# The state-space decay differences: one plain fp32 product, or a rounded part and a remainder through two one-pass products

## The chip, the cores and the metric

The kernel runs on one core of one Trainium2 chip. The metric is device microseconds of one execution; lower is better. Three runs of the kernel before took 1929.56, 1930.58 and 1933.42 us, median 1930.58 us.

## The reference

One layer of a hybrid encoder on an input of 512 rows by 1024 columns: a SwiGLU feed-forward (inner width 2816), a mixer, a second feed-forward, and root-mean-square norms around them. The mixer runs three branches on the same normed input, gates each with a sigmoid and sums them: gated linear attention (4 heads), a state-space branch (Mamba-2; 8 groups of 4 heads) and softmax attention (16 heads). What bears on this case is the state-space branch. For each group of heads, in chunks of 64 rows:

```
cum   = cumsum(dt * a)                       # within the chunk
decay = exp(where(t >= s, cum[t] - cum[s], -inf))
cb    = C_chunk @ B_chunk.T
y     = (cb * decay) @ (x * dt)  +  (C_chunk @ state) * exp(cum)
state = exp(cum[-1]) * state + B_chunk.T @ (x * dt * exp(cum[-1] - cum))
```

The difference cum[t] - cum[s] is a sum of dt * a over the rows after s up to t. The kernel forms it for all pairs at once as a matrix product: a 0/1 matrix that says "row after s" times the values dt * a, masked so that row r counts for column t only where r <= t.

## The kernel before, in words

All weights come through 297 slabs of 128 by 1024 fp32 (`RAW`, a ring of 3). For each slab ScalarE casts a rounded copy `WH` (the type fp32r, which TensorE multiplies in fewer passes) and VectorE subtracts it from the original to get the remainder `WL` (`lo`, L1396). Activations are split in the same way (`UH`, `UL`). A big product is then 24 matmuls of 512 columns per slab (`fm`, L511): rounded by rounded, rounded by remainder, remainder by rounded.

Work is ordered by hand: each engine has its own program, and semaphores tie them. The state-space stage is a loop of seven rounds (`project` on TensorE, `ssm_round` on ScalarE and VectorE, `ssm` on GpSimd). A round projects the inputs of the next group, p, while the group before it, called inner, goes through its small products. At the end of round p VectorE runs `evict_lo` (L1660), then `group_scalars(p)`: it copies the group's scalars from `SC` to `gsc` (L1539) and writes the masked values dt * a to `M` (L1543); then comes `lo(n + 8)`, and, already in the next round, `conv_consts` (`gconv`, for which ScalarE's `conv_begin` waits, L1077), the convolution taps (L1560), `lo(n + 3)`, and `ssm_x` (`XDT` L1599, `XTE` L1601). TensorE, after the first slab product of that next round, does `ssm_turn` (transposes L653 and L656; then the difference product L662, `after_s` by `M`, plain fp32, two halves of 512 columns), a second slab product, and `ssm_cb_u` (L668; then L674 and L679, which take `XTE`). ScalarE takes the exponential of the differences into `M` (L1104). GpSimd has one large operation per group, `XD` times the skip weight (L401), which waits for `XTE`, and a power of four columns (L403). Group 0 is prepared ahead of the loop, and the small products of group 7 run behind it, beside the first merge products.

GpSimd also builds the constants at the start (`N_CONSTS` counts them; SyncE's load of `wgk` and other engines wait for the count), and computes dt and dt * a ahead of the loop in `dt_softplus`, a chain of dependent steps counted by `dt_pool`.

Of the kernel before, what the change touches and what calls it, by code (L numbers as in the profile page):

```python
# [22 lines left out]
P = 128  # L23
# [54 lines left out]
class At:  # L78
# [27 lines left out]
    def read(self):  # L106
# [11 lines left out]
        "att_p": 4, "att_pt_a": 4, "att_hi": 2,  # L118
    },
    "vector": {  # L120
        "conv_const": 1, "group_const": 1, "group_norm": 1, "da_masked": 1, "xdt_ready": 1, "xte_ready": 1, "cb_masked": 1,
        "m_ready": 1, "conv_done": 4, "ssm_chain": 13, "ssm_y": 4, "ssm_var": 1, "ssm_scaled": 4, "ssm_lo": 2,
        "gla_t": 2, "gla_qh": 1, "gla_qt": 1, "gla_kh": 1, "gla_a_masked": 1, "gla_chain": 7, "gla_var": 1,
        "gla_o_ready": 4, "gla_lo": 2,
        "att_scored": 16, "att_neg": 4, "att_recip": 4, "att_pt_b": 8, "att_o": 4, "att_lo": 2,
    },
    "gpsimd": {"xd_ready": 1, "ssm_rstd": 1, "gla_rstd": 1},
    "tensor": {
        "xb_turned": 1, "seg_done": 1, "cb_done": 1, "u_done": 2, "intra_done": 1, "inter_done": 1,
        "ssm_turned": 1,  # L130
# [12 lines left out]
def last(name, r):  # L143

    return PER[name] * (r + 1) + PER[name] if not isinstance(r, int) or r >= 0 else PER[name]


def build(nc, a, out):

    ctx = ExitStack()  # L150
    with ctx:
        def sb(name, shape, dt=F32, stack=None):
            return (stack or ctx).enter_context(nc.sbuf_tensor(name, shape, dt))
# [17 lines left out]
        LR = sb("LR", [LR_ROWS, T], F32R)  # L171
        var4 = sb("var4", [P, TT])
        rstd4 = sb("rstd4", [P, TT])
        SC = sb("SC", [P, 24, HS])
        gconv = sb("gconv", [P, 20])
        ggrp = sb("ggrp", [P, 6])
        gsc = sb("gsc", [P, 24, HPG])
        minus_a = sb("minus_a", [P, HS])
        ut = sb("ut", [P, 3, T])
        gate_th = ut  # L180
        wgk_raw = ut[0:LR_ROWS, 2, :]
        WGK = sb("WGK", [LR_ROWS, 512], F32R)
# [29 lines left out]
        XTE = sb("XTE", [P, TT, 256], F32, w)  # L212
        XD = sb("XD", [P, TT, 256], F32, w)
        BK = sb("BK", [P, TT, P], F32, w)
        M = sb("M", [P, TT, HPG, CH], F32, w)
        CBM = sb("CBM", [P, TT, CH], F32, w)
        SS = sb("SS", [P, NCH, 256], F32, w)
# [1 line left out]
        Y = sb("Y", [P, TT, 256], F32, w)  # L219
        ssm_dump = sb("ssm_dump", [P, 256], F32, w)  # L220
        ss4 = sb("ss4", [P, TT], F32, w)
        w.close()
        r.close()

# [88 lines left out]
        def inc(ins, name):  # L313
            return ins.then_inc(sems[name], 1)
# [9 lines left out]
        def bc(ap, n):  # L324

            return ap.unsqueeze(len(ap.shape)).to_broadcast(list(ap.shape) + [n])
# [37 lines left out]
        def _(pool):  # L364
# [4 lines left out]
            def link(ins):  # L369

                step[0] += 1
                ins.then_inc(consts, 1)
                pool.wait_ge(consts, step[0])
# [7 lines left out]
            link(nc.gpsimd.affine_select(out=after_s[:], in_=ones[:], compare_op=ALU.is_gt, fill=0.0, base=0,  # L381
                                         pattern=[[-1, P]], channel_multiplier=1))
            link(nc.gpsimd.memset(after_s[CH:P, 0:CH], 0.0))
            link(nc.gpsimd.affine_select(out=upto_t[:], in_=ones[:], compare_op=ALU.is_ge, fill=0.0, base=0,
                                         pattern=[[1, P]], channel_multiplier=-1))
            link(nc.gpsimd.memset(upto_t[0:CH, CH:P], 0.0))
# [4 lines left out]
            def norm(k):  # L391
                pool.wait_ge(norm_var, k + 1)
                nc.gpsimd.tensor_tensor(rstd4[:], var4[:], minus_half[:], ALU.pow).then_inc(norm_rstd, 1)

            def ssm(g):

                pool.wait_ge(sems["xte_ready"], after("xte_ready", g))
                pool.wait_ge(sems["group_norm"], after("group_norm", g))
                d = ggrp[:, 2:6].unsqueeze(1).unsqueeze(3).to_broadcast([P, TT, HPG, CH])
                x4 = XD[:].rearrange("p j (r c) -> p j r c", r=HPG)  # L400
                inc(nc.gpsimd.tensor_tensor(x4, x4, d, ALU.mult), "xd_ready")  # L401
                pool.wait_ge(sems["ssm_var"], after("ssm_var", g))
                inc(nc.gpsimd.tensor_tensor(rstd4[:], var4[:], minus_half[:], ALU.pow), "ssm_rstd")  # L403
# [16 lines left out]
            def dt_softplus():  # L420


                step = [0]

                def link(ins):
                    step[0] += 1
                    ins.then_inc(dt_pool, 1)
                    pool.wait_ge(dt_pool, step[0])

                g = nc.gpsimd  # L430
                v, low, e, s, z2, z = (dtw[:, k, :] for k in range(6))
                dt = SC[:, 4:8, :].rearrange("p j h -> p (j h)")
                pool.wait_ge(dt_act, 1)
                pool.wait_ge(dt_dve, 4)
                link(g.tensor_tensor(z, e, z, ALU.mult))
                link(g.tensor_tensor(z2, z, z, ALU.mult))
                link(g.tensor_scalar(s, z2, 1.0 / 17, 1.0 / 15, ALU.mult, ALU.add))
                for odd in (13, 11, 9, 7, 5, 3):
                    link(g.tensor_tensor(s, s, z2, ALU.mult))
                    link(g.tensor_scalar(s, s, 1.0 / odd, None, ALU.add))  # L440
                link(g.tensor_tensor(s, s, z2, ALU.mult))
                link(g.tensor_scalar(s, s, 2.0, 2.0, ALU.mult, ALU.add))
                link(g.tensor_tensor(s, s, z, ALU.mult))
                link(g.tensor_scalar(low, v, 0.0, None, ALU.max))
                link(g.tensor_tensor(dt, s, low, ALU.add))
                pool.wait_ge(dt_act, 2)
                link(g.tensor_scalar(s, dt, -1.0, None, ALU.mult))
                link(g.tensor_tensor(SC[:, 0:4, :], s.rearrange("p (j h) -> p j h", h=HS), over_tiles(minus_a[:]),
                                     ALU.mult))
                assert step[0] == DA_READY, step  # L450


            for m in range(POOL_SQUARES):
# [21 lines left out]
                                        ALU.subtract).then_inc(ul_ready, 1)  # L475
            dt_softplus()
            with pool.Fori(0, NG) as i:
                ssm(i)

            pool.wait_ge(sems["ssm_lo"], last("ssm_lo", NG - 1))  # L480
# [17 lines left out]
        def _(pe):  # L498
# [148 lines left out]
            def ssm_turn(g):  # L647
                pe.wait_ge(sems["conv_done"], last("conv_done", g))
                pe.wait_ge(sems["ssm_lo"], last("ssm_lo", g - 1))
                pe.wait_ge(sems["cb_masked"], last("cb_masked", g - 1))  # L650
                for j in range(TT):
                    for f in range(2):
                        nc.tensor.transpose(I01[:, j * 256 + f * P:j * 256 + (f + 1) * P],  # L653
                                            XT[:, f, j * P:(j + 1) * P], ident[:])
                for j in range(TT):
                    ins = nc.tensor.transpose(I2[:, j * P:(j + 1) * P], BT[:, j * P:(j + 1) * P], ident[:])  # L656
                inc(ins, "xb_turned")
                pe.wait_ge(sems["da_masked"], last("da_masked", g))
                pe.wait_ge(sems["ssm_y"], after("ssm_y", g - 1, 0))
                rhs = M[:].rearrange("p j r t -> p (j r t)")  # L660
                for s in range(2):
                    ins = mm(I34[:, s * T:(s + 1) * T], after_s[:], rhs[:, s * T:(s + 1) * T], start=True, stop=True)  # L662
                inc(ins, "seg_done")

            def ssm_cb_u(g):
# [713 lines left out]
        def _(dve):  # L1379
# [114 lines left out]
            def dt_to_end():  # L1494
                dve.wait_ge(dt_act, 6)
                te = SC[:, 8:12, :].rearrange("p j h -> p (j h)")
                V.tensor_tensor(te, te, SC[:, 4:8, :].rearrange("p j h -> p (j h)"), ALU.mult).then_inc(dt_dve, 1)

                V.memset(SS[:, 0, :], 0.0).then_inc(dt_dve, 1)
                dve.wait_ge(dt_dve, 6)  # L1500
# [36 lines left out]
            def group_scalars(g):  # L1537

                inc(V.tensor_copy(gsc[:], SC[:, :, bass.ds(HPG * g, HPG)]), "group_const")  # L1539
                dve.wait_ge(sems["group_const"], after("group_const", g))  # L1540
                dve.wait_ge(sems["intra_done"], last("intra_done", g - 1))
                da = gsc[:, 0:4, :].rearrange("p j r -> p (j r)")
                inc(V.tensor_tensor(M[:].rearrange("p j r t -> p (j r) t"), bc(da, CH),  # L1543
                                    causal[:].unsqueeze(1).to_broadcast([P, TT * HPG, CH]), ALU.mult), "da_masked")

            def group_norm(g):

# [158 lines left out]
            def ssm_first():  # L1706

                n, wn = At(N_SSM), At(W_SSM)
                dt_logits()
                conv_silu(0, 0)  # L1710
                conv_taps(0, 1, n + 1, wn + 1)
                dt_reciprocal()
                conv_taps(0, 2, n + 2, wn + 2)
                lo(n + 5)
                conv_silu(0, 1)
                conv_silu(0, 2)
                conv_taps(0, 3, n + 3, wn + 3)
                lo(n + 6)
                conv_silu(0, 3)
                dve.wait_ge(lr_split, 1)  # L1720
                V.tensor_tensor(LR[64:LR_ROWS, :], dtv[64:LR_ROWS, :], LR[64:LR_ROWS, :].bitcast(F32),
                                ALU.subtract).then_inc(lr_ready, 1)
                dt_to_end()
                group_scalars(0)
                z_silu(0, wn + 4)
                lo(n + 7)
                lo(n + 8)
# [228 lines left out]
                                       ALU.mult, ALU.mult).then_inc(out_ready, 1)  # L1956


N_CONSTS = 11
DT_ABS, DA_READY = 2, 22  # L1960
POOL_SQUARES = 4
GK_EVICTED = 2 * HG
P_OFF = {3: 0, 2: 512, 0: 896, 1: 1024}
# [114 lines left out]
```

## Time and profile before

| what | value |
|---|---|
| median of 3 runs | 1930.58 us (1929.56 to 1933.42) |
| profiled execution, first to last instruction (span) | 1927.9 us; its own whole time is not listed apart from the runs |
| TensorE (PE) busy | 1890.9 us, 98% |
| VectorE (DVE) busy | 949.6 us, 49% |
| ScalarE (ACT) busy | 608.4 us, 32% |
| GpSimd (POOL) busy | 131.9 us, 7% |
| granted TensorE clock, mean | 0.994 of full speed |

The span is the time between the first and the last recorded instruction. PE counts matmuls, PEld the weight loads ahead of them. An engine's busy share says nothing of where its work is late; that is read from the order of instructions in time, where a line gives the start, the length, the engine, the source line and the operation, and in square brackets how long the engine sat idle before it and what it waited for.

### The profile page before, as it was taken

Reading aid. Unit: us, or ns where it says so; the run is one execution under the profiler, and the core shown is the slowest. Engines: PE = TensorE matmul, PEld = TensorE weight load, DVE = VectorE, ACT = ScalarE, POOL = GpSimd, SP = SyncE. Lnnn points to the kernel's source line nnn. Section 1 sums busy time; section 2 is a strip of 40 time slices with the busy share of each in tenths; the row PEclk is TensorE's granted clock in tenths of the full one; section 3 lists DMA queues with packets and bytes.
Section 4 is the critical chain, followed back from the end, with each engine's and each line's share of the span. In section 5 each row is a group of like instructions: output and inputs, shape, how many; then the busy total and the mean of one; then the engine's idle time right before and its main releaser. Section 6 shows DMA issues by size and latency. Waiting matters only on the chain.

```text
span 1927.9 us, 26675 instructions
## 1 busy us (share of the span) xinstructions
PE 1890.9 (98%) x10076; PEld 1549.9 (80%) x10076; DVE 949.6 (49%) x1320; ACT 608.4 (32%) x942; POOL 131.9 (7%) x126
## 2 busy tenths in 40 slices
PE   7999999989999999999999999999999999999997
PEld 5888888868888887788878788887888888888885
DVE  6444433377888888524333434334433544444333
ACT  4222223333444433422222333323322332222221
POOL 4111100050000010000000000000000011111000
PEclk9999999989999999999999999999999999999998
DMA  4222232211222221222222212212222223222321
GB/s 158 98 97 92 95 108 98 98 66 66 65 75 73 70 76 66 69 101 81 77 66 66 98 65 72 74 59 66 88 98 98 93 93 98 98 93 94 108 98 65
DMA packets 47355, 164.95 MB, mean 86 GB/s; under 512 B 5520, under 2 KB 6672, under 8 KB 47296
## 3 DMA queue, kind: packets, MB, share of 16 engines
q1 hardware_dynamic: 43584, 158.10, 24.2%
q10 hardware_dynamic: 3712, 6.03, 1.0%
q8 instruction: 41, 0.67, 0.1%
q14 instruction: 18, 0.15, 0.0%
HBM read 162.01 MB, written 2.10 MB: 85 GB/s over the span
## 4 chain that ended last, share of the span: by engine, by line
PE 75%; issue 19%; DVE 3%; POOL 1%; ACT 1%; DMA 0%; POOLq 0%; ACTq 0%; SPq 0%; DVEq 0%
PE G L511 35%; PE G L562 12%; PE I L511 8%; PE G L527 6%; PE I L871 2%; PE I L900 2%; POOL hid L413 1%; PE I L849 1%; PE I L848 1%; PE I L688 1%; PE I L888 1%; PE I L705 1%; PE I L696 1%; PE I L662 1%; PE G L745 1%
## 5 line engine op out<-in xcount | busy, mean ns | idle before, releaser
L1396 DVE TENSOR_TENSOR WL<-RAW,WH 128x1024 fp32r<-128x1024 f32 x297 | 375.2, 1267 | 332.0 <-ACT WH L993 324.0
L993 ACT CAST WH<-RAW 128x1024 fp32r<-128x1024 f32 x297 | 308.8, 1045 | 232.3 <-PE I L511 131.9
L511 PE MATMUL G<-UH,WH 128*128 128x512 f32 x1136 | 287.4, 395 | 0.0
L511 PE MATMUL G<-UL,WH 128*128 128x512 f32 x1136 | 280.7, 389 | 0.0
L511 PE MATMUL G<-UH,WL 128*128 128x512 f32 x1136 | 280.5, 389 | 0.0
L511 PEld LDWEIGHTS G<-UH,WH 128*128 128x128 f32 x1136 | 211.5, 188 | 50.9 <-issue 7.8
L511 PEld LDWEIGHTS G<-UL,WH 128*128 128x128 f32 x1136 | 213.2, 188 | 44.7
L511 PEld LDWEIGHTS G<-UH,WL 128*128 128x128 f32 x1136 | 213.2, 188 | 44.3
L562 PE MATMUL G<-WH,UH 128*128 128x256 f32 x640 | 93.3, 289 | 5.4 <-DVE WL L1396 5.4
L562 PEld LDWEIGHTS G<-WH,UH 128*128 128x128 f32 x640 | 83.6, 194 | 9.4 <-issue 8.4
L562 PE MATMUL G<-WL,UH 128*128 128x256 f32 x640 | 91.0, 285 | 0.0
L562 PE MATMUL G<-WH,UL 128*128 128x256 f32 x640 | 90.7, 285 | 0.0
L511 PE MATMUL I<-HL,WH 128*128 128x512 f32 x352 | 89.9, 395 | 0.0
L511 PE MATMUL I<-HH,WL 128*128 128x512 f32 x352 | 89.9, 395 | 0.0
L511 PE MATMUL I<-HH,WH 128*128 128x512 f32 x352 | 89.9, 395 | 0.0
L413 POOL TENSOR_TENSOR hid<-hid,rms 128x512 f32<-128x512 f32 x44 | 56.8, 1290 | 398.3 <-ACT hid L1027 398.3
L562 PEld LDWEIGHTS G<-WH,UL 128*128 128x128 f32 x640 | 83.3, 194 | 0.0
L562 PEld LDWEIGHTS G<-WL,UH 128*128 128x128 f32 x640 | 83.3, 194 | 0.0
L1031 ACT CAST HH<-hid 128x512 f32 (+1 forms) x44 | 27.3, 621 | 170.3 <-DVE hid L1448 170.3
L1027 ACT ACTIVATE hid<-hid 128x512 f32<-128x512 f32 x44 | 27.8, 632 | 165.3 <-DVE hid L1443 165.3
L511 PEld LDWEIGHTS I<-HL,WH 128*128 128x128 f32 x352 | 66.1, 188 | 16.1
L511 PEld LDWEIGHTS I<-HH,WL 128*128 128x128 f32 x352 | 66.1, 188 | 16.0
(286 smaller groups left out, 2231.7 us busy)
## 6 DMA issues: line engine op xcount, KB each, us to landing
RAW<-in_slabs SPq DMA_DIRECT2D x297, 512.0 KB, 3.4
h<-in_x SPq DMA_DIRECT2D x4, 512.0 KB, 7.0
bias<-in_rel ACTq DMA_DIRECT2D x16, 128.0 KB, 2.8
out_y<-h ACTq DMA_DIRECT2D x8, 256.0 KB, 2.2
bias<-in_rel ACTq DMA_DIRECT2D x16, 112.0 KB, 2.5
cst<-in_cst SPq DMA_DIRECT2D x1, 168.0 KB, 3.5
ut<-in_wgk SPq DMA_DIRECT2D x3, 32.0 KB, 8.4
```

Of the source, the lines that this page charges most:

```text
L413: nc.gpsimd.tensor_tensor(hid[:, t, :], hid[:, t, :], rms[:], ALU.mult).then_inc(gate_rms, 1)
L511: ins = mm(dst, W[:, n.slot, (k - k0) * P:(k - k0 + 1) * P], R[:, k, :], start=begin and which == 0 and k == k0, stop=end and which == 2 a ...
L527: ins = mm(dst, W[:, n.slot, k * P:(k + 1) * P], R[:, k, :], start=piece == 0 and k == 0, stop=piece == 5 and k == KT - 1)
L562: ins = mm(dst, U[:, k, j * P:(j + 1) * P], W[:, (n + k // 4).slot, (k % 4) * 256:(k % 4 + 1) * 256], start=which == 0 and k == 0, stop=wh ...
L662: ins = mm(I34[:, s * T:(s + 1) * T], after_s[:], rhs[:, s * T:(s + 1) * T], start=True, stop=True)
L688: ins = mm(I01[s, j * 256 + rr * CH:j * 256 + (rr + 1) * CH], M[s, j, rr, :], XDT[s, j, rr * CH:(rr + 1) * CH], start=True, stop=True)
L871: ins = mm(dst, AQ[par][s, f, i * P:(i + 1) * P], AK[par][s, f, 0:(i + 1) * P], start=True, stop=True)
L900: ins = mm(I01[:, i * CH:(i + 1) * CH], PT[:, col:col + P], AV[:, b, e * CH:(e + 1) * CH], start=b == 0, stop=b == i)
L993: nc.scalar.copy(WH[:, n.slot, :], RAW[:, n.slot, :]).then_inc(split_hi, 1)
L1027: A(hid[:, t, :], hid[:, t, :], ACT.Silu).then_inc(gate_ready, 1)
L1031: nc.scalar.copy(HH[:, bass.ds(ft, 1), :].rearrange("p a t -> p (a t)"), hid[:, t, :]).then_inc(hh_ready, 1)
L1396: V.tensor_tensor(WL[:, n.slot, :], RAW[:, n.slot, :], WH[:, n.slot, :].bitcast(F32), ALU.subtract).then_inc(split_lo, 1)
```

## The change

The product of `after_s` and the masked dt * a is done in two parts. GpSimd rounds dt * a to fp32r (`DAH`), and keeps the rounded value and the remainder as eight more rows of `SC` (so `SC` and `gsc` grow from 24 to 32 rows). VectorE masks the rounded part into `MSH`, GpSimd masks the remainder into `MSL`, and TensorE sums two fp32r products per half. `MSH` takes two thirds of the memory of `ut`; `MSL` takes that of `M`, which the exponential fills later as before. A rounded copy of the 0/1 matrix, `after_r`, is made with the constants.

```diff
@@ memory
-        SC = sb("SC", [P, 24, HS])
+        SC = sb("SC", [P, 32, HS])
-        gsc = sb("gsc", [P, 24, HPG])
+        gsc = sb("gsc", [P, 32, HPG])
-        ut = sb("ut", [P, 3, T])
+        early = ExitStack()
+        ut = sb("ut", [P, 3, T], F32, early)
+        early.close()
+        sb("first_gate", [P, T])
+        MSH = sb("MSH", [P, 2 * T], F32R)
...
+        prep = ExitStack()
+        MSL = sb("MSL", [P, 2 * T], F32R, prep)
+        prep.close()
         M = sb("M", [P, TT, HPG, CH], F32, w)
...
+        after_r = sb("after_r", [P, P], F32R, w)
+        DAH = sb("DAH", [P, TT * HS], F32R, w)
@@ GpSimd
             link(nc.gpsimd.memset(after_s[CH:P, 0:CH], 0.0))
+            link(nc.gpsimd.tensor_copy(after_r[:], after_s[:]))
...
+            def da_lo(g):
+                pool.wait_ge(sems["group_const"], after("group_const", g))
+                pool.wait_ge(sems["intra_done"], last("intra_done", g - 1))
+                inc(nc.gpsimd.tensor_tensor(MSL[:].rearrange("p (q t) -> p q t", t=CH),
+                                            bc(gsc[:, 28:32, :].rearrange("p j r -> p (j r)"), CH),
+                                            causal[:].unsqueeze(1).to_broadcast([P, TT * HPG, CH]), ALU.mult),
+                    "da_lo_masked")
...
                 assert step[0] == DA_READY, step
+                da = SC[:, 0:4, :].rearrange("p j h -> p (j h)")
+                link(g.tensor_copy(DAH[:], da))
+                link(g.tensor_copy(SC[:, 24:28, :].rearrange("p j h -> p (j h)"), DAH[:].bitcast(F32)))
+                link(g.tensor_tensor(SC[:, 28:32, :].rearrange("p j h -> p (j h)"), da, DAH[:].bitcast(F32),
+                                     ALU.subtract))
...
             with pool.Fori(0, NG) as i:
+                da_lo(i)
                 ssm(i)
@@ TensorE, ssm_turn
-                pe.wait_ge(sems["da_masked"], last("da_masked", g))
+                pe.wait_ge(sems["da_hi_masked"], last("da_hi_masked", g))
+                pe.wait_ge(sems["da_lo_masked"], last("da_lo_masked", g))
                 pe.wait_ge(sems["ssm_y"], after("ssm_y", g - 1, 0))
-                rhs = M[:].rearrange("p j r t -> p (j r t)")
                 for s in range(2):
-                    ins = mm(I34[:, s * T:(s + 1) * T], after_s[:], rhs[:, s * T:(s + 1) * T], start=True, stop=True)
+                    dst = I34[:, s * T:(s + 1) * T]
+                    mm(dst, after_r[:], MSH[:, s * T:(s + 1) * T], start=True, stop=False)
+                    ins = mm(dst, after_r[:], MSL[:, s * T:(s + 1) * T], start=False, stop=True)
@@ VectorE, group_scalars
-                da = gsc[:, 0:4, :].rearrange("p j r -> p (j r)")
-                inc(V.tensor_tensor(M[:].rearrange("p j r t -> p (j r) t"), bc(da, CH),
-                                    causal[:].unsqueeze(1).to_broadcast([P, TT * HPG, CH]), ALU.mult), "da_masked")
+                da = gsc[:, 24:28, :].rearrange("p j r -> p (j r)")
+                inc(V.tensor_tensor(MSH[:].rearrange("p (q t) -> p q t", t=CH), bc(da, CH),
+                                    causal[:].unsqueeze(1).to_broadcast([P, TT * HPG, CH]), ALU.mult), "da_hi_masked")
@@ VectorE, ahead of the loop
                 dt_to_end()
+                dve.wait_ge(dt_pool, DA_SPLIT)
                 group_scalars(0)
@@
-N_CONSTS = 11
+N_CONSTS = 12
+DA_SPLIT = DA_READY + 3
```

## Rows read from the trace of the kernel before

**Rows 1.** Page, part 1: engine, busy us, share of the span, instructions.
```profile
PE 1890.9 (98%) x10076; PEld 1549.9 (80%) x10076; DVE 949.6 (49%) x1320; ACT 608.4 (32%) x942; POOL 131.9 (7%) x126
```

**Rows 2.** Busy time by window, one loop round: us, then each engine, granted clock, DMA.
```profile
490.00:535.00 45.00, 45.00 (x331) 38.16 (x329) 37.94 (x58) 17.65 (x29) 3.31 (x2) 1.00 0.22 70
```

**Rows 3.** Chain that ended last, group 1: start us, us, engine, line, count.
```profile
490.66 1.72 PE I L662 x4
492.38 5.48 PE G L511 x24
```

**Rows 4.** Timeline, group 1: start us, us, engine, line, operation, [idle before].
```profile
487.62 0.20 DVE L1539 COPY gsc<-SC 128x96 f32 x1
487.86 1.23 DVE L1543 TENSOR_TENSOR M<-gsc,causal 128x1024 f32<-128x1024 f32 x1
489.00 1.22 DVE L1396 TENSOR_TENSOR WL<-RAW,WH 128x1024 fp32r<-128x1024 f32 x1
...
490.39 0.30 PEld L662 LDWEIGHTS I<-M,after_s 128*128 128x128 f32 x2
...
490.43 0.78 ACT L1077 ACTIVATE CV<-G,gconv 128x512 f32<-128x512 f32 x1 [3.20 <-DVE gconv L1534]
...
495.75 1.22 DVE L1601 TENSOR_TENSOR XTE<-XD,gsc 128x1024 f32<-128x1024 f32 x1
...
496.88 0.68 DVE L1579 SCALAR_TENSOR_TENSOR XT<-TH,CV 128x512 f32<-128x512 f32 x1
497.04 2.30 POOL L401 TENSOR_TENSOR XD<-XD,ggrp 128x1024 f32<-128x1024 f32 x1 [15.72 <-DVE XTE L1601]
...
498.41 1.13 PE L674 MATMUL I<-XTE,BK 64*128 64x256 f32 x8
```

**Rows 5.** GpSimd by source line: duration ns min/median/max, first and last start, form.
```profile
L401 POOL TENSOR_TENSOR XD<-XD,ggrp x8: 1912/2296/2302, 451.4 to 763.0; 128x1024 f32<-128x1024 f32 x8
L413 POOL TENSOR_TENSOR hid<-hid,rms x44: 1286/1288/1300, 32.3 to 1785.0; 128x512 f32<-128x512 f32 x44
L465 POOL CAST WGK<-ut x1: 619/619/619, 26.8 to 26.8; 96x512 fp32r<-96x512 f32 x1
```

**Rows 6.** Timeline, group 7, behind the loop.
```profile
759.40 1.23 DVE L1396 TENSOR_TENSOR WL<-RAW,WH 128x1024 fp32r<-128x1024 f32 x1 [0.74 <-ACT WH L993]
...
761.68 1.22 DVE L1601 TENSOR_TENSOR XTE<-XD,gsc 128x1024 f32<-128x1024 f32 x1
...
762.95 1.13 PE L674 MATMUL I<-XTE,BK 64*128 64x256 f32 x8 [1.44 <-DVE XTE L1601]
...
762.98 1.91 POOL L401 TENSOR_TENSOR XD<-XD,ggrp 128x1024 f32<-128x1024 f32 x1 [13.34 <-DVE XTE L1601]
...
763.26 2.70 DVE L1610 TENSOR_TENSOR M<-M,CBM 128x1024 f32<-128x1024 f32 x1
```

**Rows 7.** Timelines of VectorE and GpSimd, ahead of the state-space stage.
```profile
396.94 1.93 DVE L1396 TENSOR_TENSOR WL<-RAW,WH 128x1024 fp32r<-128x1024 f32 x1
...
397.75 2.26 POOL L474 TENSOR_TENSOR UL<-ut,UH 128x512 fp32r<-128x512 f32 x1
...
398.79 1.76 DVE L1512 SCALAR_TENSOR_TENSOR ut<-h,cst,rms 128x512 f32<-128x512 f32 x1
```

**Rows 8.** Timeline, group 0, ahead of the loop.
```profile
433.85 0.46 POOL L448 TENSOR_TENSOR SC<-dtw,minus_a 128x128 f32<-128x128 f32 x1
...
437.55 0.21 DVE L1539 COPY gsc<-SC 128x96 f32<-128x96 f32 x1
...
445.77 1.88 PE L662 MATMUL I<-M,after_s 128*128 128x512 f32 x4
```

**Rows 9.** Timeline, start of the kernel.
```profile
4.28 0.24 POOL L388 COPY causal<-upto_t 64x64 f32<-64x64 f32 x1
...
5.11 1.77 SPq L352 DMA_DIRECT2D ut<-in_wgk  x3
...
6.92 1.04 POOL L458 TENSOR_TENSOR acc_pool<-h 128x512 f32<-128x512 f32 x1 [2.41 <-DMA h<-in_x]
```

More of the change, by code:

```diff
@@ L120 @@
     "vector": {
-        "conv_const": 1, "group_const": 1, "group_norm": 1, "da_masked": 1, "xdt_ready": 1, "xte_ready": 1, "cb_masked": 1,
+        "conv_const": 1, "group_const": 1, "group_norm": 1, "da_hi_masked": 1, "xdt_ready": 1, "xte_ready": 1, "cb_masked": 1,
         "m_ready": 1, "conv_done": 4, "ssm_chain": 13, "ssm_y": 4, "ssm_var": 1, "ssm_scaled": 4, "ssm_lo": 2,
@@ L126 @@
     },
-    "gpsimd": {"xd_ready": 1, "ssm_rstd": 1, "gla_rstd": 1},
+    "gpsimd": {"da_lo_masked": 1, "xd_ready": 1, "ssm_rstd": 1, "gla_rstd": 1},
     "tensor": {
@@ L450, in dt_softplus @@
                 assert step[0] == DA_READY, step
+                da = SC[:, 0:4, :].rearrange("p j h -> p (j h)")
[3 more added lines that the diff above has]
+                                     ALU.subtract))
+                assert step[0] == DA_SPLIT, step
             for m in range(POOL_SQUARES):
```

## Prediction

> **What bounds the kernel now.** I read the busy shares first. TensorE is busy 98% of the span [rows 1], so a microsecond counts only if it reaches TensorE's order of work. Then I cut the stretch that the change touches into its rounds by the busy time of windows. In the window of group 1 TensorE is busy for all 45.00 us at full granted clock, while VectorE works 37.94 and GpSimd 3.31 [rows 2]; the five rounds after it have the same distances to 0.1 us. The chain of waits then shows what the product in question costs there: its four records (two per plain fp32 matmul) take 1.72 us, and the 24 fp32r matmuls of the same width behind them 5.48 us [rows 3]. So TensorE waits for nobody in the loop, and shortening its work shortens the kernel, as long as the feeders stay ahead. How far ahead they are is the next question, and the timeline of one round answers it [rows 4]. The reader is to see two margins in it. The scalars for the next group come at 487.62 to 487.82, and TensorE's weight load for the product at 490.39: 2.57 us, of which VectorE's mask uses 1.23. And `XTE` is ready at 495.75 + 1.22 = 496.97, its reader starts at 498.41; a reader that does wait for it starts 0.05 us after its end (762.95 against 761.68 + 1.22 = 762.90) [rows 6], so this margin is 498.41 - 496.97 - 0.05 = 1.39 us.
>
> **The change, part by part.**
>
> *The product.* Four plain records go (1.72 us per group); four fp32r matmuls of the same 512 columns come, at 5.48 / 24 = 0.228 us each, 0.91 us. On TensorE: 0.81 us less per group [rows 3], 6.5 us over eight groups if nothing else moved.
>
> *VectorE's mask.* Same shape, same two inputs, another target, rounded: a rounded subtraction of that size takes the same 1.22 [rows 4], so 0. The copy to `gsc` grows by a third, from 0.20 us [rows 4]: at most 0.07, I take 0.03.
>
> *GpSimd's mask.* New: 128 x 1024, two SBUF inputs, one a scalar repeated along 64 elements. Not in the trace. The nearest row is `XD`, the same size, also with a repeated operand: 1.91 us undisturbed [rows 5]. From above: `hid`, two full operands, 1.29 us for 512 elements, so at most 2.58. From below: a one-input cast of 512, 0.62, so at least 1.24. I take 1.91, by far the most alike.
>
> *The two masks against each other.* Both begin when the copy to `gsc` is done, and the trace shows that such operations do not run side by side. Where `XD` ran from 762.98 to 764.89, VectorE's `M` from 763.26 took 2.70 instead of 1.22, as if begun at 764.74, 0.15 before GpSimd's recorded end [rows 6]. The other way round, `XD` of group 1 began at 497.04 under VectorE's `XT` (to 497.56) and ended at 499.34, 1.78 after it [rows 4]. And where VectorE has the next operation queued, GpSimd goes between: `WL` to 398.87, then `UL` (begun 397.75, 2.26 instead of 1.27) and only then `ut`, 1.76 long [rows 7].
>
> The Trainium skill, "SBUF — State Buffer", section "Who interferes with whom", says the same as a rule: a VectorE instruction with two SBUF inputs and a GpSimd instruction that reads SBUF exclude each other for a whole instruction. It makes no exception for a repeated scalar, which none of the rows above has on VectorE's side; by the rule the sum is the one below, without it the first rival.
>
> So in a round like that of group 1 (all times as in rows 4):
> 1. VectorE is first or GpSimd is; the sum is nearly the same. VectorE's mask ends at 489.09 + 0.03 = 489.12, GpSimd's at 489.12 + 1.78 = 490.90.
> 2. TensorE's load comes at 490.95 instead of 490.39: 0.56 us of stall, against 0.81 saved. So far a gain of 0.25.
> 3. `lo` behind the mask on VectorE, begun at 489.00, now begins at 490.90 - 0.15 = 490.75: 1.75 us late. Behind it are queued the `gconv` constants; ScalarE has already stood idle 3.20 us for them; then the taps, another `lo`, `XDT`, `XTE`, all without a gap that could absorb it. `XTE` ends at 496.97 + 1.75 = 498.72.
> 4. Its reader L674 starts at 498.77 instead of 498.41. TensorE alone would have come there 0.25 early, so it stalls 0.61, and the round ends up **0.36 us longer**. What comes later in the round follows TensorE again.
>
> This holds for groups 1 to 6: 6 x 0.36 = +2.16.
>
> Group 0 is prepared early: scalars at 437.76, product at 445.77 [rows 8]. The masks are both done by 437.76 + 1.23 + 1.9, near 441. The gain is whole, **-0.81**.
>
> Group 7 has no second slab product before its `XTE`; TensorE already waits 1.44 us for it, and VectorE before it 0.74 us for ScalarE [rows 6]. The 0.81 is lost in that wait, and of the 1.75 us 0.74 is absorbed: **+1.0**.
>
> *The new waits.* On GpSimd only `XD` of the same group is queued behind the new mask; GpSimd stood idle 15.72 us before it [rows 4], so it is not late. On TensorE everything is queued behind the wait for the remainder, which is why its 0.56 us count in full.
>
> *Edits at nothing.* The constant `after_r`: a copy of at most 0.3 us with its step, on GpSimd, which idles 2.41 us before its first square; SyncE's wgk load, which counts the constants, was issued at 5.11 against 4.52 for the last one [rows 9]. The split of dt * a: three steps of at most 0.46 us with their gaps after 434.31, so near 436, before VectorE gets to the scalars at 437.55 [rows 8]; were it later, group 0 has 6 us. The exponential waits for a product that is not later than ScalarE reaches it. The memory of `ut` is free by then: nothing waits for it.
>
> Sum: -0.81 + 2.16 + 1.0 = **+2.35 us**. With P for GpSimd's mask alone it is 7P - 11.0 us, zero at P = 1.57. The span 1927.9 becomes 1930.25; the runs' median lies 2.7 above that span, and I keep the distance: **1932.9 us**.
>
> **The rivals.**
>
> *They run side by side.* The masks share a tiny operand, and no row shows a repeated scalar on VectorE held up. Then GpSimd ends near 489.8, before the load; `lo` is held only from 489.00 to 489.66, less than the 1.39 of margin. Rounds gain 0.70 (0.81 if `lo` is not held either), group 7 nothing: -0.81 - 6 x 0.70 = -5.0, at best 7 x -0.81 = -5.7: **1925.6** to 1924.9. A short mask belongs here as well: P = 1.24 gives -2.3, 1928.3. Against it: every overlap of two such operations in the rows ends in a wait.
>
> *The remainder comes a whole operation later* (the slower side). One mechanism: GpSimd's mask is what TensorE waits for, and it ends later than at 490.90. Either VectorE keeps its turn through the queued `lo` (to 490.22), so that the mask ends at 492.03 and TensorE stalls 1.69: +0.88 in six rounds, about +0.85 in group 7, -0.81: +5.3, **1935.9**. Or the mask runs at the rate of `hid`, P = 2.58: +7.0, 1937.6. It decides from P = 2.13, or from the first turn that goes to `lo` (7P - 11.0 = 3.9, the bound of no change). Against it: rows 7 for the turn, `XD` for the rate. For it: one operand of the mask is a full row of 64, not four numbers.
>
> The Trainium skill, "GPSIMD Engine Reference", section 3.1, counts about 2.6 cycles per element for any two-input operation and gives 4.50 us for 2048 elements; half of that, an estimate of 2.25 us, would make the sum +4.7. `XD` at 1.91 [rows 5] does not follow it.
>
> *The new products are not one-pass.* Were each fp32r product of `after_r` two records of 0.43 us, TensorE would do 1.72 us more per group, and the kernel would be 14 us slower, 1945. Against it: every other fp32r matmul of this width [rows 3].
>
> **How the numbers follow.** My forecast 0.50, side by side or a short mask 0.22, a late remainder 0.26, not one-pass 0.02. The forecast alone would be 1930 to 1935 (runs differ by some 2 us each way). The range takes in most of the first two rivals, with the bounds of P: 1925.2 to 1937.2. This kernel's measurement can tell 0.2%, 3.9 us, from no change. Faster than that is most of the first rival, 0.19; slower is the late remainder, its edge of my forecast, and the last rival, 0.29; between them 0.52.
>
> **What would show it.** Right: the four products in 0.91 us; GpSimd's new operation recorded at about 3.0 us (1.1 of it waiting) in groups 1 to 6; the `lo` behind the mask at about 2.9 instead of 1.22; a stall of about 0.6 us before the product and another of 0.6 before L674 with `XTE` as its releaser. Wrong in the first way: new operation at 1.9, `lo` at 1.9 or less, no stall. Wrong in the second: stall before the product well over 1 us, and none before L674. The whole forecast falls if anything outside the state-space stage changes length.

## The result, and the profile after

The changed kernel takes 1918.49 us (1918.34 to 1921.05, 4 runs) against 1931.61 us (1929.56 to 1933.42, 4 runs) before: a ratio of 0.9937, 95% interval [0.9923, 0.9951]. It is 13.1 us faster. I had forecast 2.3 us slower, with a range that ended at 1925.2 on the fast side.

Page of the changed kernel, part 1 (columns as in [rows 1]; its span is 1916.6 us):

```profile
PE 1874.7 (98%) x10076; PEld 1550.2 (81%) x10076; DVE 961.6 (50%) x1320; ACT 608.1 (32%) x942; POOL 156.7 (8%) x138
```

TensorE does as many instructions as in [rows 1], in 16.2 us less. VectorE and GpSimd work 12.0 and 24.8 us more. The first place to look is the round that the change edits. Busy time by window in the changed kernel, one round, from L702 (L674 before) to the next; columns as in [rows 2]:

```profile
494.08:539.13 45.05, 44.23 (x326) 37.90 (x327) 39.31 (x57) 17.65 (x30) 6.17 (x3) 1.00 0.21 69
```

In [rows 2] TensorE is busy without a gap; here 0.82 us of a round are idle. Measured from one such reader to the next the round was 44.73 us (498.41 to 722.04 over five rounds) and is now 45.06 (449.02 to 674.32): **0.33 us longer**. The timeline of the changed kernel, the same place of a round as [rows 4], one round on (start us, us, engine, line, operation, [idle before, and what ended it]):

```profile
528.01 0.22 DVE L1567 COPY gsc<-SC 128x128 f32 x1
528.26 1.23 DVE L1571 TENSOR_TENSOR MSH<-gsc,causal 128x1024 fp32r<-128x1024 f32 x1
528.38 2.86 POOL L409 TENSOR_TENSOR MSL<-gsc,causal 128x1024 fp32r<-128x1024 f32 x1 [6.54 <-DVE gsc L1567]
529.40 2.93 DVE L1424 TENSOR_TENSOR WL<-RAW,WH 128x1024 fp32r<-128x1024 f32 x1
...
531.49 0.49 PE L689 MATMUL I<-MSH,after_r 128*128 128x512 f32 x1 [0.43 <-POOL MSL L409]
...
532.54 0.78 ACT L1105 ACTIVATE CV<-G,gconv 128x512 f32<-128x512 f32 x1 [4.92 <-DVE gconv L1562]
...
537.86 1.22 DVE L1629 TENSOR_TENSOR XTE<-XD,gsc 128x1024 f32<-128x1024 f32 x1
...
539.13 1.14 PE L702 MATMUL I<-XTE,BK 64*128 64x256 f32 x8 [0.39 <-DVE XTE L1629]
```

The reader sees the whole predicted chain: GpSimd's mask recorded at 2.86 us and ending 1.75 us after VectorE's, the subtraction behind VectorE's mask at 2.93 instead of 1.22, a stall of TensorE before the product, ScalarE 1.72 us longer idle for `gconv` than in [rows 4], and a second stall before `XTE`'s reader. Group 7, behind the loop, in the changed kernel, against [rows 6]:

```profile
759.89 1.21 DVE L1629 TENSOR_TENSOR XTE<-XD,gsc 128x1024 f32<-128x1024 f32 x1
...
761.16 1.67 PE L702 MATMUL I<-XTE,BK 64*128 64x256 f32 x8 [2.33 <-DVE XTE L1629]
```

TensorE waits 2.33 us where it waited 1.44. The waits of the changed kernel on TensorE in that stage (engine, line waited for, releaser: us in total, times, longest):

```profile
PE I L702 <- DVE XTE L1629: 4.6, 7, 2.3
...
PE I L689 <- POOL MSL L409: 2.6, 6, 0.4
```

So the part that I had worked out made the kernel slower, as forecast. The gain is elsewhere. Where, the chain that ended last shows, read down its large pieces. Before (start us, us, engine, tensor, line, instructions):

```profile
29.14 228.53 PE G L511 x1008
257.68 123.19 PE I L511 x528
...
796.45 110.94 PE G L511 x480
...
1364.78 138.18 PE G L511 x600
1508.56 39.20 PE I L511 x168
```

The changed kernel (the same line of the helper is L537 here):

```profile
28.86 228.51 PE G L537 x1008
257.37 119.68 PE I L537 x528
...
794.54 108.80 PE G L537 x480
...
1360.41 136.00 PE G L537 x600
1501.85 38.08 PE I L537 x168
```

The first 1008 matmuls, which stream the normed input, take the same time. The 528 that stream the hidden values take 3.51 us less, and so on down the kernel. The distances between these starts account for all of it: up to the first block -0.28; from there to the 480 -1.63 (of which the 528 are -3.51, and the masks give some 2 back); to the 600 -2.46; to the 168 -2.34; from the 168 to the end, which holds another 528 of the same kind, -4.6. The sum is -11.3, the difference of the two spans (1927.9 and 1916.6). Nothing in the change touches these matmuls. What the change does touch is their addresses. `SC` and `gsc` are larger, by 1024 and 128 bytes per partition, and lie ahead of `ut`, so that `ut` and every tensor behind it starts 1152 bytes later in its partition. In the build, the weights `WH`, `WL` and the normed input `UH`, `UL`, which lie ahead of `SC`, start at byte 128 modulo 512 in both kernels; the streamed operands behind `ut` (`HH`, `HL`, `SH`, `GH`, `AH`, `MH` and their remainders) start at 0 modulo 512 before, and at 128 after.

### The profile page after: what moved, and what is told of

Same layout as the page of the kernel before. It is cut to its first block, busy times and chain, and to the rows that moved or that the text cites. A ratio compares the mean times of both kernels' runs of the same rounds, so it can differ in the third digit from the quotient of the medians.

```text
span 1916.6 us, 26704 instructions
## 1 busy us (share of the span) xinstructions
PE 1874.7 (98%) x10076; PEld 1550.2 (81%) x10076; DVE 961.6 (50%) x1320; ACT 608.1 (32%) x942; POOL 156.7 (8%) x138
## 3 DMA queue, kind: packets, MB, share of 16 engines
q1 hardware_dynamic: 43584, 158.10, 24.8%
## 4 chain that ended last, share of the span: by engine, by line
PE 69%; issue 21%; DVE 5%; POOL 2%; ACT 2%; DMA 0%; DVEq 0%; ACTq 0%; POOLq 0%; SPq 0%
PE G L537 32%; PE G L588 12%; PE I L537 8%; PE G L553 6%; PE I L899 2%; PE I L928 2%; DVE WL L1424 2%; POOL hid L432 1%; PE I L877 1%; PE I L876 1%; PE I L716 1%; PE I L916 1%; DVE CV L1588 1%; PE I L724 1%; PE G L773 1%
## 5 line engine op out<-in xcount | busy, mean ns | idle before, releaser
L1424 DVE TENSOR_TENSOR WL<-RAW,WH 128x1024 fp32r<-128x1024 f32 x297 | 387.5, 1309 | 325.0 <-ACT WH L1021 317.4
L537 PE MATMUL G<-UH,WH 128*128 128x512 f32 x1136 | 284.2, 392 | 0.0
L537 PE MATMUL G<-UL,WH 128*128 128x512 f32 x1136 | 280.7, 389 | 0.0
L537 PE MATMUL G<-UH,WL 128*128 128x512 f32 x1136 | 280.5, 389 | 0.0
L537 PEld LDWEIGHTS G<-UH,WH 128*128 128x128 f32 x1136 | 211.8, 188 | 47.6 <-issue 4.4
L537 PEld LDWEIGHTS G<-UL,WH 128*128 128x128 f32 x1136 | 213.2, 188 | 44.5
L537 PEld LDWEIGHTS G<-UH,WL 128*128 128x128 f32 x1136 | 213.2, 188 | 44.3
L537 PE MATMUL I<-HL,WH 128*128 128x512 f32 x352 | 87.6, 389 | 0.0
L537 PE MATMUL I<-HH,WL 128*128 128x512 f32 x352 | 87.6, 389 | 0.0
L537 PE MATMUL I<-HH,WH 128*128 128x512 f32 x352 | 87.6, 389 | 0.0
L537 PEld LDWEIGHTS I<-HH,WL 128*128 128x128 f32 x352 | 66.1, 188 | 13.7
L537 PEld LDWEIGHTS I<-HL,WH 128*128 128x128 f32 x352 | 66.1, 188 | 13.7
```

Source lines behind the costliest of these rows:

```text
L537: ins = mm(dst, W[:, n.slot, (k - k0) * P:(k - k0 + 1) * P], R[:, k, :], start=begin and which == 0 and k == k0, stop=end and which == 2 a ...
L1424: V.tensor_tensor(WL[:, n.slot, :], RAW[:, n.slot, :], WH[:, n.slot, :].bitcast(F32), ALU.subtract).then_inc(split_lo, 1)
```

## The experiments

**The place alone.** The kernel before with 128 bytes ahead of `ut`, and no other edit:

```diff
         minus_a = sb("minus_a", [P, HS])
+        sb("gap", [P, 32])
         ut = sb("ut", [P, 3, T])
```

> The kernel before, with one unused tensor of 128 bytes per partition ahead of ut, so that every tensor behind it starts 128 bytes later; no instruction changes. Theory A (placement): the changed kernel won because SC and gsc grew by 1152 bytes, which moved every streamed operand but UH and UL from a multiple of 512 bytes to 128 beyond one, and each of 2016 fp32r matmuls of 512 columns that stream them costs about 6.6 ns less (123.19 us against 119.68 us for the 528 of one down projection). It expects the same here without the change: 395 ns becomes 389 on HH, HL, SH, SL, GH, GL, AH, AL, MH, ML, 13.3 us less, about 1918 us. Theory B (the split products themselves, or what they free): nothing in this kernel is split, so 1931 us and 395 ns.

1917.32 us (1916.39 to 1919.55) against 1930.83 (1929.31 to 1932.95, 15 runs): 0.9929 [0.9914, 0.9944]. An empty gap gives the whole gain. The chain of waits of this kernel has the lengths of the changed kernel, to 0.01 us:

```profile
29.66 228.52 PE G L512 x1008
258.18 119.68 PE I L512 x528
...
793.30 108.80 PE G L512 x480
...
1359.17 136.00 PE G L512 x600
1500.61 38.08 PE I L512 x168
```

A matmul of 512 columns thus came every 123.19 / 528 = 233.3 ns before, and every 119.68 / 528 = 226.7 ns here: 6.65 ns each. There are 2016 of the kind that moved (1056 with the hidden values, 384, 192, 192 and 192 with the four operands of the mixer): 13.4 us. The recorded durations of one form show it too, by source line (form, count: ns min/median/max, first and last start, tile). Before:

```profile
L511 PE MATMUL G<-UL,WH x1136: 389/389/395, 30.8 to 1786.8; 128*128 128x512 f32 x190
...
L511 PE MATMUL I<-HL,WH x352: 392/395/398, 259.4 to 1910.1; 128*128 128x512 f32 x176
```

With the gap:

```profile
L512 PE MATMUL I<-HL,WH x352: 389/389/389, 259.8 to 1897.6; 128*128 128x512 f32 x176
```

**The change without the move.** The changed kernel with `minus_a` taken from ahead of `ut` to another place, so that everything behind starts at 0 modulo 512 again:

```diff
-        minus_a = sb("minus_a", [P, HS])
...
         DAH = sb("DAH", [P, TT * HS], F32R, w)
+        minus_a = sb("minus_a", [P, HS], F32, w)
```

> The changed kernel, with minus_a (128 bytes) placed behind DAH instead of ahead of ut, so that ut and all behind it start at a multiple of 512 bytes again, as in the kernel before. Theory A expects the loss of the placement's gain, 395 ns on the streamed operands, and what the split products alone do: the sum of the prediction, +2.3 us on the kernel before, about 1934 us. Theory B expects the time of the changed kernel, 1918.5 us.

1932.54 us (1931.43 to 1935.37, 11 runs): 1.0011 [1.0002, 1.0020], +1.7 us. The 528 matmuls are back at their old length, in the chain of this kernel:

```profile
257.34 123.19 PE I L537 x528
```

So the rounded part and the remainder, as they stand, cost 1.7 us (by the interval 0.4 to 3.9), and the gain belongs to the addresses alone. At the new place the change costs about as much, 1918.49 - 1917.32 = 1.2 us, though these two were not run side by side.

**Is it the place itself, or its relation to the weights?** The kernel before, with `WH` and `WL` alone moved, to 0 modulo 512, where the streamed operands are (what lies behind them moves by 512 and keeps its remainder):

```diff
+        sb("gap1", [P, 96])
         WH = sb("WH", [P, RING, SLAB], F32R)
         WL = sb("WL", [P, RING, SLAB], F32R)
+        sb("gap2", [P, 32])
```

> The kernel before with WH and WL starting at a multiple of 512 bytes (they start 128 beyond one), all other tensors at the same remainder as before. If a streamed operand is slow by its own start address (A1), nothing changes: 395 ns on HH and its like, 389 on UH and UL, 1931 us; L562, which streams WH and holds UH, would go from 285 to some 290 ns. If it is slow by its start relative to the weights that are loaded meanwhile (A2), HH and its like become 389 ns, and UH and UL as streamed operands 395, about 14 us more in sum, 1945 us.

1935.24 us in one run. The hidden values, at the same remainder as before, are fast now, and the normed input, at the same remainder too, is slow. Chain and source line of this kernel:

```profile
29.03 234.24 PE G L513 x1008
263.27 119.70 PE I L513 x528
```

```profile
L513 PE MATMUL G<-UL,WH x1136: 390/393/404, 30.7 to 1795.7; 128*128 128x512 f32 x190
...
L513 PE MATMUL I<-HL,WH x352: 389/389/393, 264.9 to 1915.8; 128*128 128x512 f32 x176
```

That settles the question for these products: no address is slow by itself, the distance between the streamed operand and the weights decides. `RAW`, into which the loads write, is not the partner, since neither it nor the hidden values changed remainder here. Nor are ScalarE and VectorE, which write `WH` and `WL`. In the kernel before, the 528 matmuls start 233.3 ns apart on average where VectorE is idle from one start to the next (302 times), and 233.2 ns apart where it works all the while (152 times). For ScalarE it is 233.3 ns both ways.

The size that I had expected, some 14 us, is missed: the span grew by 5.6. My sum was off. Taken from each matmul's start to the next one's, waits included, the 4056 matmuls of 512 columns that stream the normed input take 20.2 us more in all, and the 2016 of the other kind 12.2 us less (13.4 by the spacing of the block alone). The 1920 products of 256 columns, which hold the normed input and stream the weights, take 1.9 us less, and the rest 0.4 us less: +5.7.

Those 256-column products (L562 before) are the exception that I did not expect. Modulo 512, their two operands started alike before and start 128 bytes apart here, and they are no slower. Chain, 96 of them in a row, first before, then here:

```profile
471.27 11.71 PE G L562 x96
```

```profile
473.98 11.59 PE G L564 x96
```

So what follows holds for 512 columns only.

**Which distances?** The kernel before with gaps of 32 to 192 bytes between the operands, so that each streams from another start: relative to the weights, modulo 512, `GL` 0, `SH` +32, `AH` and `SL` +64, `HL` +96, `AL` +128, `MH` +192, `ML` +256, `HH` -96, `GH` -64. The pattern of the edit (ten such gaps of 8 to 48 words):

```diff
+        sb("gap1", [P, 8], F32, r)
...
+        sb("gap10", [P, 16], F32, w)
```

> The kernel before with unused tensors ahead of the split operands, so that each starts at another remainder of 512 bytes: HH 32, GH 64, GL 128, SH 160, AH 192, SL 192, HL 224, AL 256, MH 320, ML 384. By A1 GL at 128 gives 389 ns. If only multiples of 512 are slow, all give 389 and the time is about 1918 us; if multiples of 256 are, AL gives 395; if every start off a multiple of 64 is, HH, SH and HL give 395 or more. Theory B expects 395 at every place.

1928.74 us in one run. By source line or tile, this kernel:

```profile
L521 PE MATMUL I<-HH,WH x352: 392/397/400, 257.4 to 1907.6; 128*128 128x512 f32 x176
...
L521 PE MATMUL I<-HL,WH x352: 392/396/403, 259.3 to 1909.2; 128*128 128x512 f32 x176
...
L521 PE MATMUL G<-SL,WH x120: 387/392/398, 766.8 to 899.1; 128*128 128x512 f32 x120
...
L521 PE MATMUL G<-AL,WH x56: 390/393/404, 1365.8 to 1499.8; 128*128 128x512 f32 x56
...
L521 PE MATMUL G<-GH,WH x48: 394/394/394, 1375.0 to 1486.9; 128*128 128x512 f32 x48
...
L521 PE MATMUL G<-GL,WH x48: 388/389/398, 1376.9 to 1488.8; 128*128 128x512 f32 x48
...
L521 PE MATMUL I<-MH,WH x56: 388/394/398, 1507.4 to 1542.5; 128*128 128x512 f32 x56
...
L521 PE MATMUL I<-ML,WH x56: 387/389/397, 1509.3 to 1544.3; 128*128 128x512 f32 x56
```

Medians of 389 stand at the distances 0 and 256 alone (`GL`, `ML`); at 32 to 128 off them it is 392 to 397. Consecutive matmuls of mixed kinds overlap in these records, so the single ns here are weaker than the lengths of whole blocks. Read from start to start, over the last four of eight matmuls in a row, 0 and 256 give 228.1 ns, +64 gives 228.9, +128 gives 230.3 and the others 233 to 237; so +64 is not clearly apart from 0. That 256 is as good as 0 was therefore tried with a whole kernel: the gap of the first experiment, three times as long.

```diff
         minus_a = sb("minus_a", [P, HS])
+        sb("gap", [P, 96])
         ut = sb("ut", [P, 3, T])
```

> The kernel before with 384 unused bytes ahead of ut: the streamed operands start 256 bytes beside the weights, modulo 512. If the fast case needs the same remainder of 512 bytes, 395 ns stays and 1931 us; if the same remainder of 256 is enough (in the run with ten places ML, 256 away, had a median of 389), 389 ns and about 1917.5 us.

1919.00 us in one run, beside 1931.00 for the kernel before (9 runs on that chip); the chain of this kernel:

```profile
259.24 119.68 PE I L512 x528
```

The block is as short as at distance 0. `GH` at -64 and `MH` at +192, also 256 apart, have the same median of 394 above. As far as these pairs show, the relation repeats every 256 bytes.

**The masks without the turn-taking.** The changed kernel, with the remainder masked by VectorE as well, right behind the rounded part:

```diff
-                da_lo(i)
...
+                inc(V.tensor_tensor(MSL[:].rearrange("p (q t) -> p q t", t=CH),
+                                    bc(gsc[:, 28:32, :].rearrange("p j r -> p (j r)"), CH),
+                                    causal[:].unsqueeze(1).to_broadcast([P, TT * HPG, CH]), ALU.mult), "da_lo_masked")
```

> The changed kernel (its place in memory kept), with the remainder masked by VectorE right behind the rounded part, not by GpSimd. Theory C (the masks exclude each other): the 0.33 us that each of six rounds lost against the kernel before came from GpSimd's 1.78 us between VectorE's mask and its next subtraction. Two masks on VectorE hold that subtraction up by only 1.16 us, less than the margin of 1.39 us before XTE: no wait for XTE in the six rounds, no wait for the remainder, rounds about 0.56 us shorter than in the changed kernel, group 7 about 0.5: 3.9 us in sum, about 1914.6 us. Theory D (the loss is from the wider scalars and the added wait itself): nothing of that changes, 1918.5 us.

1916.36 us (1915.00 to 1918.63): 0.9922 [0.9908, 0.9935], against the kernel before. A round is 44.49 us instead of 45.06, and group 7 is 0.58 us shorter; the traces give 4.0 us in sum, as expected. The median is only 2.1 us below the changed kernel's, but the two were not run side by side. Timeline of this kernel, the same place in a round:

```profile
530.06 1.22 DVE L1572 TENSOR_TENSOR MSL<-gsc,causal 128x1024 fp32r<-128x1024 f32 x1
531.20 1.22 DVE L1423 TENSOR_TENSOR WL<-RAW,WH 128x1024 fp32r<-128x1024 f32 x1
...
539.22 1.13 PE L701 MATMUL I<-XTE,BK 64*128 64x256 f32 x8 [0.46 <-DVE XTE L1631]
```

Both masks take 1.2 us, nothing is held up, and the product has no wait. The wait for `XTE` stays, at 0.46, because TensorE now arrives earlier: the product takes 0.81 us less and waits for nothing, and I had left that out when I set the 1.16 us against the margin of 1.39.

**The remainder a round earlier.** GpSimd idles for most of a round. Its mask for the next group needs only `SC`, which is complete ahead of the loop, and the memory of `M`, free when the last output of the group before is out. So it is moved behind `XD` of the group before:

```diff
-                da_lo(i)
...
+                    pool.wait_ge(sems["ssm_y"], last("ssm_y", g - 1))
+                    scal = SC[:, 28:32, bass.ds(HPG * g, HPG)]
...
+                if ahead:
+                    da_lo(g + 1)
```

> The changed kernel, with GpSimd masking the remainder of the next group straight from SC as soon as the last step of Y of the group before is done (some 6 us earlier, when VectorE mostly waits for ScalarE), not at the copy to gsc. Theory C expects the 2.93 us subtraction back at 1.22, no wait for XTE or for the remainder in the six rounds, each 0.81 us shorter than in the kernel before, that is 1.14 shorter than in the changed one, group 7 as in the kernel before: 7.8 us in sum, about 1910.7 us. Theory D: 1918.5 us. If the mask meets the steps of Y there (0.31 us of margin before the transposes of Y), up to 1 us per round comes back as a wait there.

1912.26 us (1911.77 to 1915.33): 0.9903 [0.9887, 0.9918] against the kernel before, the **fastest of all, ahead of both kernels**. A round is 43.93 us, 0.80 less than before, which is the 0.81 of the product; so the mask lost nothing beside the steps of Y. Most of the 18.7 us by which this version leads the kernel before is still the place in memory. The fair partner is the kernel before at the same place, 1917.32 us in the first experiment: 5.1 us, not run side by side. The traces give 5.5 (0.72 in group 0, 0.80 in each of six rounds, nothing in group 7). Timeline of this kernel:

```profile
519.02 2.18 POOL L412 TENSOR_TENSOR MSL<-SC,causal 128x1024 fp32r<-128x1024 f32 x1 [22.44 <-DVE Y L1680]
...
529.03 1.23 DVE L1576 TENSOR_TENSOR MSH<-gsc,causal 128x1024 fp32r<-128x1024 f32 x1
530.18 1.22 DVE L1429 TENSOR_TENSOR WL<-RAW,WH 128x1024 fp32r<-128x1024 f32 x1
...
531.58 0.48 PE L694 MATMUL I<-MSH,after_r 128*128 128x512 f32 x1
...
538.77 1.13 PE L707 MATMUL I<-XTE,BK 64*128 64x256 f32 x8
```

The mask ends at 521.20, 10.4 us before the product starts; neither the product nor `XTE`'s reader has a wait in brackets, and the subtraction behind VectorE's mask is back at 1.22. The one-pass products do pay, some 5 us, once their feeding is off the path.

## Why the prediction was wrong

The step that failed stands under "Edits at nothing" and "VectorE's mask": the growth of `SC` and `gsc` was costed as a copy that takes 0.03 us more, and the memory of `ut` was called free because nothing waits for it. I priced what the new rows cost the engines that write them, and not what they do to the address of every tensor declared behind them. The sum put that term at nothing. It is -13.5 us in the runs of the empty gap in the kernel before (by the interval -16.6 to -10.8), 13.4 us by the spacing of the matmuls, and it goes away when the change is put back at the old addresses. The warning that I gave myself, that the forecast falls if anything outside the state-space stage changes length, is how it fell.

None of the rivals was it. All three were about the masks and the product, and the range reached only as far as these could go.

The rest of the working held in direction and, with the exceptions below, in size:

| step | predicted | measured |
|---|---|---|
| GpSimd's mask alone | 1.91 us | 1.90 us (group 0 of the last experiment) |
| GpSimd's mask, recorded | 3.0 us | 2.86 us, all eight |
| its end after VectorE's mask | 1.78 us | 1.75 us |
| stall before the product | 0.56 us | 0.43 us |
| the subtraction behind the mask | 2.9 us | 2.93 us |
| stall before `XTE`'s reader | 0.61 us | 0.39 us |
| a round of the loop | +0.36 us | +0.33 us |
| group 0 | -0.81 us | -0.72 us (from the difference product to `XTE`'s reader, 7.91 us before, 445.77 to 453.68, and 7.19 after, 441.83 to 449.02) |
| group 7 | +1.0 us | +0.88 us (from group 6's `XTE` reader to its own, 40.91 us before, 722.04 to 762.95, and 41.79 after, 719.37 to 761.16) |
| sum | +2.35 us | about +2.1 us in the profiles; +1.7 [0.4, 3.9] in the runs at the old place |

GpSimd's mask undisturbed is read from the version with the remainder a round earlier, by source line (ns min/median/max, first and last start); its shortest one is group 0's, at 433.67, and the others begin under a VectorE product (in the round shown above one that ends at 519.44):

```profile
L412 POOL TENSOR_TENSOR MSL<-SC,causal x8: 1902/2184/2187, 433.7 to 738.7; 128x1024 fp32r<-128x1024 f32 x8
```

That is the rate of `XD`, as assumed, and not that of `hid`.

The median at the old place, 1932.54, is 0.4 us from the forecast of 1932.9. That closeness is in part luck: as a difference it is +1.7 against +2.35, and single runs differ by some 2 us. The first rival, side by side, is refuted by the timeline: a repeated scalar is held up like any other operand. The second, the remainder a whole operation late, as well: GpSimd goes between VectorE's mask and the queued subtraction, as [rows 7] had it. The third too: four matmuls of the product follow one another like the other one-pass ones.

The Trainium skill, "SBUF — State Buffer", section "Who interferes with whom", has the lock as a rule: the traces agree (2.93 us for a subtraction that takes 1.22 alone). The same section says that TensorE has two independent read ports and never waits on anyone. That it waits for another engine is not seen here either (the spacing is the same whether VectorE and ScalarE work or not), but the matmuls differ by 6.65 ns each with the distance of their two operands, and I take the measurement.

What stays open: why the distance matters. The runs show that it does, for one-pass products of 512 columns, how much, and that 256 bytes are as good as 0; why the products of 256 columns do not show it is open as well; whether the two reads meet in the same part of the memory is a guess, and no run measures it. In the third experiment `WH` and `WL` moved together, so the loaded weights of the running matmul and those of the next one were not told apart.

## What to carry to other kernels

A change that grows a tensor moves every tensor declared behind it: before pricing the edit, write down the addresses of the operands of the costliest loop before and after. When a whole-kernel gain has no place in the stage that was edited, compare the same block of untouched instructions in the two chains; then try the old kernel with an empty gap, and the new one without the move, and judge the change itself between kernels at the same addresses. And where a helper engine shares a lock with a busy one, give its work to a time when the busy one does not follow it on the path.

## What was not expected of the hardware

At a mean granted clock of 0.99 in all these runs, practically the upper level of 2.4 GHz, TensorE does a 512-column one-pass matmul (fp32r, one record each, where plain fp32 has two) every 226.7 ns when the streamed operand's start and the weights' start are 0 or 256 bytes apart modulo 512, and every 233.3 ns at 128 below (232.4 in the normed input's block, 128 above): 2.9%, over 2016 matmuls 13.4 us, 0.7% of this kernel. Products of 256 columns were not slower at 128 (11.59 us for 96, against 11.71 at 0).
